# Sampled attention of a hybrid decoder layer: value products of the selected blocks moved ahead of the local and dilated scores

## The chip, the cores and the metric

The kernel runs on one core of a Trainium2 chip. The metric is the time of one execution on the device, in microseconds (us). Engines are called TensorE (PE; its weight loads PEld), VectorE (DVE), ScalarE (ACT), GpSimd (POOL) and SyncE (SP, which issues most transfers).

## What is computed

One decoder layer (`DEPTH = 1`) is applied to a prompt of 512 tokens and to 8 sampled sequences of 4 new tokens each, which have 4096 tokens of cached keys and values:

```python
x = x + 0.5 * swiglu(rms_norm(x, g0), ffn_in0, ffn_out0)
mix, states = token_mixer(rms_norm(x, g1), ...)
x = x + mix @ w_out
x = x + 0.5 * swiglu(rms_norm(x, g2), ffn_in1, ffn_out1)
```

The change concerns a part of `token_mixer` for the 8 sampled sequences alone. For them three attentions are computed, all as a masked softmax of scaled scores times values:

- the **selected blocks**: every token of a sequence has 8 blocks of 64 cached tokens, chosen by the scores of compressed keys; `slc_attend` is `softmax(q @ k[blocks] * SCALE) @ v[blocks]`, 6 query heads over 2 key/value heads;
- the **local window**: the last 512 tokens, same heads;
- three **dilated windows** (width 128, 512, 2048; every 1st, 4th, 16th token), 2 heads each, mixed by their softmax denominators.

The results are gated, concatenated with the pooled part and multiplied with `w_out`.

## The kernel before

The program is written by hand, one instruction stream per engine, with semaphores between them. The order in each stream is the order in the source; nothing reorders it. It runs the compressed caches, the first feed-forward block, the input projection, the prompt's attention, then the sampled attention (from about 953 to 1116 us), the output projection and the second feed-forward block.

The sampled attention is a loop over the 8 sequences `b`, in the streams of five engines:

- **GpSimd** gathers the rows of the selected blocks (`load_slc`, L740 and L743): nine gathers per sequence, into one of two buffers (`KV[b % 2]`). The gathers of sequence `b + 2` are issued when `slc_values(b)` is done (`pva`). **SyncE** loads the local and dilated windows (`load_wd`) two sequences ahead, when both value blocks of the sequence before in that buffer are done (`pva`, `pvb`).
- **VectorE** packs the gathered keys of each of the 4 tokens into a tile of 80 rows (`pack(b, t)`, L2160), two packs (0 and 1) ahead in the sequence before, two (2 and 3) at the start; there are two pack buffers, so pack `t` waits until the tile two before it is turned. It forms the maximum of the selected scores (`shift_a`, L2190 to L2192) and of the local and dilated scores (`shift_b`, L2201 to L2207), the reciprocals of the sums (L2216; L2224 and L2225), and sets up the queries of the next sequence (`pads`). In the kernel before the sums L2224 and L2225 stand at the end of the turn and wait for the exponentials `expb`.
- **TensorE** transposes everything ("turns", all recorded on L1188): keys as tiles T0 to T3 (selected, from the packs) and T4 to T7 (local and dilated), the exponentials as EA and ES (selected), EW (local) and ED (dilated), and the finished results as F. The turned tiles go through three banks of PSUM in the order of the table `TURN`; turn `n` waits until turn `n - 3` was copied out. It also does the products: `token_scores` (scores of the selected blocks, L1225 to L1229), `scores(b, 4)` to `scores(b, 7)` (local and dilated, L1205, L1208, L1211 to L1215), `slc_values` (L1242, L1246) and `wd_values` (L1258 to L1264).
- **ScalarE** copies each turned tile out of PSUM (L1593), takes the exponentials (`exps_a`, L1606; `exps_b`, L1611 and L1613), and scales the results out of PSUM: L1643 and L1644 for local and dilated, L1671 (four copies, into the one buffer `OEA`) for the selected blocks.

The order in TensorE's stream before, for sequence `b`: T1, T2, T3; EW of `b - 1`; `token_scores(b)`; ED of `b - 1`; T4; `wd_values(b - 1)`; T5, scores 4, T6, scores 5, T7, scores 6; F of `b - 1`; scores 7; EA and ES of `b`; T0 of `b + 1`; `slc_values(b)`.

So the local and dilated value products run one sequence late, and the selected ones run at the end of their own.

Of the kernel before, what the change touches and what calls it, by code (L numbers as in the profile page):

```python
# [18 lines left out]
ALU = mybir.AluOpType  # L19
ACT = mybir.ActivationFunctionType  # L20
AX = mybir.AxisListType

P = 128
D = 1024
KD = D // P
TP, NB, TS = 512, 8, 4
# [140 lines left out]
def build(nc, I, O):  # L167
    ctx = ExitStack()
    with ctx:
# [252 lines left out]
        turned_keys = lambda x: KTT[x] if x < 4 else KTW[x % 2]  # L422
        EA, EW, ED = DEC[:, 5120:5600], DEC[:, 5600:6112], DEC[:, 6112:6592]
        ETS = DEC[:, 6720:6848]
        OEA, OEB, VN, ETD = DEC[:, 6592:6720], DEC[:, 7104:7488], DEC[:, 7616:8128], DEC[:, 8128:9280]

        ZEROS = DEC[:, 5600:9280]
        etd = lambda g, j: ETD[:, (4 * g + j) * P:(4 * g + j + 1) * P]
# [32 lines left out]
        for b in range(NB + 1):  # L461
            names = [("T", b, x) for x in range(1 if b else 0, 4)] if b < NB else []
            names += [("EW", b - 1), ("ED", b - 1)] if b else []
            names += [("T", b, x) for x in range(4, 8)] if b < NB else []
            names += [("F", b - 1)] if b else []
            names += [("EA", b), ("ES", b)] if b < NB else []
            names += [("T", b + 1, 0)] if b + 1 < NB else []
            for name in names:
                TURN[name] = len(TURN)

        def turn_bank(name):
            return PS[:, TURN[name] % NRB, :]
# [291 lines left out]
        def _(pe):  # L764
# [416 lines left out]
            def turns(name, tiles, w, end=None):  # L1181

                n = TURN[name]
                if n >= NRB:
                    pe.wait_ge(sa["copied"], n - NRB + 1)
                for y, tile in enumerate(tiles):
                    rows, cols = tile.shape
                    mm = pe.transpose(turn_bank(name)[0:cols, y * w:y * w + rows], tile, ident[0:rows, 0:rows])  # L1188
                mm.then_inc(sa["turn"], 1)

            def keys(b, x):
                if x < 4:
                    pe.wait_ge(sa["pack"], 4 * b + x + 1)
                elif x == 4:
                    pe.wait_ge(ld_wd[b % 2], 96 * (b // 2 + 1))
                tiles, w = cached(b, x)
                turns(("T", b, x), tiles, w)
# [68 lines left out]
            def back(b):  # L1266

                pe.wait_ge(sa["oea"], b + 1)
                pe.wait_ge(sa["oeb"], b + 1)
                turns(("F", b), [OEA] + [OEB[:, g * P:(g + 1) * P] for g in range(3)], P)  # L1270

            def exps_w(b):
                pe.wait_ge(sa["expb"], b + 1)
                turns(("EW", b), [EW[:, j * P:(j + 1) * P] for j in range(4)], P)

            def exps_d(b):
                turns(("ED", b), [ED[:, j * P:min(480, (j + 1) * P)] for j in range(4)], P)
# [3 lines left out]
            for b in range(NB + 1):  # L1281
                if b < NB:
                    keys(b, 1)
                    keys(b, 2)
                    keys(b, 3)
                if b:
                    exps_w(b - 1)
                if b < NB:
                    token_scores(b)
                if b:  # L1290
                    exps_d(b - 1)
                if b < NB:
                    keys(b, 4)
                if b:
                    wd_values(b - 1)
                else:
                    pe.wait_ge(pa["oq0"], QT_TILES)
                    pe.wait_ge(pa["oq1"], QT_TILES)
                if b < NB:
                    keys(b, 5)  # L1300
                    scores(b, 4)
                    keys(b, 6)
                    scores(b, 5)
                    keys(b, 7)
                    scores(b, 6)
                if b:
                    back(b - 1)
                if b < NB:
                    scores(b, 7)
                    pe.wait_ge(sa["expa"], b + 1)  # L1310
                    turns(("EA", b), [EA[:, SEL7 * j:SEL7 * j + SEL7 + TS] for j in range(4)], P)
                    turns(("ES", b), [EA[:, SC1:SC1 + P]], P)
                    if b + 1 < NB:
                        keys(b + 1, 0)
                    slc_values(b)


            pe.wait_ge(sa["ex"], 1)
# [31 lines left out]
        def _(act):  # L1350
# [240 lines left out]
            def copied(name, dst, src):  # L1591
                act.wait_ge(sa["turn"], TURN[name] + 1)
                return act.activation(dst, src, ACT.Copy)  # L1593
# [28 lines left out]
            for b in range(NB + 1):  # L1622
                if b < NB:
                    for x in range(1 if b else 0, 4):
                        keys_copied(b, x)
                if b:
                    name = ("EW", b - 1)
                    copied(name, ETW[:, :, :].rearrange("p j c -> p (j c)"), turn_bank(name)).then_inc(sa["copied"], 1)
                    name = ("ED", b - 1)
                    ps = turn_bank(name)  # L1630
                    for g in range(2):
                        copied(name, diagonal(ETD[:, g * 512 + 32:g * 512 + 32 + 4 * (P + 1)]),
                               ps[:, g * P + 32:g * P + 40].rearrange("p (h t) -> p t h", h=2))
                    copied(name, ETN[:, 0, :], ps[:, 2 * P:3 * P])
                    copied(name, ETN[0:96, 1, :], ps[0:96, 3 * P:4 * P]).then_inc(sa["copied"], 1)
                if b < NB:
                    exps_a(b)
                    keys_copied(b, 4)
                    keys_copied(b, 5)
                if b:  # L1640
                    act.wait_ge(sa["pvb"], b)
                    act.wait_ge(sa["rib"], b)
                    act.activation(OEB[0:24, 0:P], PS[0:24, 7, 0:P], ACT.Copy, scale=RIB[0:24, :])  # L1643
                    act.activation(OEB[32:40, :], PS[32:40, 7, P:4 * P], ACT.Copy, scale=RIB[32:40, :])\  # L1644
                        .then_inc(sa["oeb"], 1)
                if b < NB:
                    keys_copied(b, 6)
                    keys_copied(b, 7)
                if b:
                    name = ("F", b - 1)  # L1650
                    ps = turn_bank(name)
                    copied(name, OP[:, b - 1, 0, :].rearrange("p (n t) -> p t n", t=TS),
                           ps[:, 0:P].rearrange("p (t n) -> p t n", t=TS)[:, :, 0:6])
                    copied(name, OP[:, b - 1, 1, :], ps[:, P:P + 24])
                    copied(name, OD[:, b - 1, :, :], ps[:, P:4 * P].rearrange("p (g n) -> p g n", g=3)[:, :, 32:40])\
                        .then_inc(sa["copied"], 1)
                if b < NB:
                    name = ("EA", b)
                    R = SEL7 + TS
                    copied(name, ETA[0:R, :, :].rearrange("p j c -> p (j c)"), turn_bank(name)[0:R, :])\  # L1660
                        .then_inc(sa["copied"], 1)
                    name = ("ES", b)
                    copied(name, ETS, turn_bank(name)[:, 0:P]).then_inc(sa["copied"], 1)
                    if b + 1 < NB:
                        keys_copied(b + 1, 0)
                    exps_b(b)
                    act.wait_ge(sa["pva"], b + 1)
                    act.wait_ge(sa["ria"], b + 1)
                    for t in range(TS):
                        r = slice(32 * t, 32 * t + 6)  # L1670
                        last = act.activation(OEA[r, :], PS[r, 6, t * P:(t + 1) * P], ACT.Copy, scale=RIA[r, :])  # L1671
                    last.then_inc(sa["oea"], 1)


            act.wait_ge(sa["pva"], NB)
# [19 lines left out]
        def _(dve):  # L1695
# [498 lines left out]
            def shift_b(b):  # L2194
# [11 lines left out]
                link(V.tensor_reduce(MXB[:, 2:3], MXB[:, 0:2], AX.X, ALU.max))  # L2206
                V.tensor_scalar(NBB, MXB[:, 2:3], -SCALE, None, ALU.mult).then_inc(sa["nbb"], 1)  # L2207

            pads(0)
            dve.wait_ge(ld_mask, 16)  # L2210
            for b in range(NB):
                pack(b, 2)
                pack(b, 3)
                shift_a(b)
                dve.wait_ge(sa["expa"], b + 1)
                V.reciprocal(RIA, SUA).then_inc(sa["ria"], 1)  # L2216
                if b + 1 < NB:
                    pack(b + 1, 0)
                    pack(b + 1, 1)
                shift_b(b)  # L2220
                if b + 1 < NB:
                    pads(b + 1)
                dve.wait_ge(sa["expb"], b + 1)
                link(V.tensor_reduce(SUB[:, 2:3], SUB[:, 0:2], AX.X, ALU.add))  # L2224
                V.reciprocal(RIB[0:40, :], SUB[:, 2:3]).then_inc(sa["rib"], 1)  # L2225
            dve.wait_ge(sa["copied"], len(TURN))
            link(V.tensor_tensor(OP[:, :, :, :], OP[:, :, :, :], GW[:, :, 1:3, :], ALU.mult))
            link(V.tensor_tensor(OA, OA, OP[:, :, 0, :], ALU.add))
# [72 lines left out]
```

## Time and profile before

| | |
|---|---|
| median of 3 runs | 1597.9 us (1595.86 to 1598.83) |
| the profiled execution: its own time | 1598.45 us |
| its span, first to last instruction | 1596.6 us |
| TensorE busy | 1486.3 us (93%) |
| VectorE, ScalarE, GpSimd busy | 728.4 us (46%), 553.3 us (35%), 173.8 us (11%) |
| granted TensorE clock, mean | 0.96 of full speed |

Busy times are those of the whole span. In the rows further below, "idle before" an instruction is the time for which its engine did nothing ahead of it, and the arrow names the instruction whose end released it. In the chain of waits each line is the piece of work that the end waited for at that time. A granted clock of 1.00 is 2.4 GHz, 0.50 is 1.2 GHz; a value between is the mean of a stretch with both.

### The profile page before, as it was taken

The numbers are of one execution on the slowest core, as the hardware profiler recorded it, in microseconds if no ns is written. First come the engines' busy times: TensorE is split into PE (matmuls) and PEld (weight loads), VectorE is DVE, ScalarE is ACT, GpSimd is POOL, SyncE is SP. The second block draws the span as 40 slices with busy tenths as digits, with TensorE's granted clock in tenths as the row PEclk, the third lists the DMA queues.
The fourth block names the chain that finished last, engine by engine and source line by source line (L and its number), as shares of the span: only waits on it lengthen the run. The fifth ranks groups of instructions, "written<-read, shape, count | busy, mean of one in ns | idle before, by whom it ended". The sixth has DMA issues, their size and how long they took to land.

```text
span 1596.6 us, 29276 instructions
## 1 busy us (share of the span) xinstructions
PE 1486.3 (93%) x12329; PEld 1373.7 (86%) x12331; DVE 728.4 (46%) x1197; ACT 553.3 (35%) x906; POOL 173.8 (11%) x194
## 2 busy tenths in 40 slices
PE   2999999999999999999988978887889999999998
PEld 2788879999999999999875656776879999999998
DVE  4789975334323346345445553332663333233331
ACT  2443443223133422333424555555234432122211
POOL 4334200000000000000051005440000000000000
PEclk9999999999999999999968997888889999999999
DMA  8654413435344454242313008883213333133331
GB/s 244 232 191 165 153 52 119 145 131 162 128 154 158 122 175 138 77 165 82 110 45 92 3 27 237 242 240 116 58 49 94 91 89 109 54 96 88 89 109 56
DMA packets 192413, 195.00 MB, mean 122 GB/s; under 512 B 10902, under 2 KB 172509, under 8 KB 191773
## 3 DMA queue, kind: packets, MB, share of 16 engines
q1 hardware_dynamic: 171045, 111.64, 23.4%
q0 software_dynamic: 16928, 81.76, 15.5%
q8 instruction: 66, 1.08, 0.3%
q10 hardware_dynamic: 4352, 0.34, 0.2%
q14 instruction: 22, 0.18, 0.0%
HBM read 188.49 MB, written 31.40 MB: 138 GB/s over the span
## 4 chain that ended last, share of the span: by engine, by line
PE 86%; DVE 5%; ACT 3%; issue 2%; DMA 2%; POOL 2%; SPq 0%; ACTq 0%; DVEq 0%; POOLq 0%
PE PS L857 20%; PE PS L859 20%; PE PS L858 20%; PE PS L805 3%; PE PS L806 3%; PE PS L807 3%; PE PS L1188 3%; PE PS L1152 1%; PE PS L1263 1%; PE PS L1134 1%; PE PS L1208 1%; PE PS L837 1%; PE PS L1113 1%; DVE QTR L1834 1%; DMA BIG<-in_cache_cmp_kv,IXC 1%
## 5 line engine op out<-in xcount | busy, mean ns | idle before, releaser
L857 PE MATMUL PS<-HNH,WHI 128*128 128x272 f32 x1408 | 408.2, 290 | 7.8 <-DVE HNL L1838 6.6
L858 PE MATMUL PS<-HNL,WHI 128*128 128x272 f32 x1408 | 406.3, 289 | 0.0
L859 PE MATMUL PS<-HNH,WLO 128*128 128x272 f32 x1408 | 405.8, 288 | 0.0
L857 PEld LDWEIGHTS PS<-HNH,WHI 128*128 128x128 f32 x1408 | 266.5, 189 | 11.6 <-issue 8.1
L859 PEld LDWEIGHTS PS<-HNH,WLO 128*128 128x128 f32 x1408 | 267.2, 190 | 0.0
L858 PEld LDWEIGHTS PS<-HNL,WHI 128*128 128x128 f32 x1408 | 267.1, 190 | 0.0
L1743 DVE TENSOR_TENSOR WLO<-WR,WHI 128x1024 fp32r<-128x1024 f32 (+3 forms) x144 | 192.4, 1343 | 156.9 <-ACT WHI L1367 156.1
L1367 ACT ACTIVATE WHI<-WR 128x1024 fp32r<-128x1024 f32 (+3 forms) x144 | 164.6, 1151 | 278.7 <-DMA WR<-in_ffn_in 129.9
L857 PE MATMUL PS<-HIDH,WHI 128*128 128x272 f32 x704 | 202.4, 287 | 0.0
L859 PE MATMUL PS<-HIDH,WLO 128*128 128x272 f32 x704 | 202.4, 287 | 0.0
L858 PE MATMUL PS<-HIDL,WHI 128*128 128x272 f32 x704 | 201.9, 287 | 0.0
L805 PE MATMUL PS<-PT,CW1H 128*128 128x512 f32 x256 | 104.8, 409 | 32.2 <-DVE PT L1761 32.2
L859 PEld LDWEIGHTS PS<-HIDH,WLO 128*128 128x128 f32 x704 | 132.5, 188 | 0.0
L858 PEld LDWEIGHTS PS<-HIDL,WHI 128*128 128x128 f32 x704 | 132.2, 188 | 0.0
L857 PEld LDWEIGHTS PS<-HIDH,WHI 128*128 128x128 f32 x704 | 132.0, 188 | 0.0
L1861 DVE TENSOR_TENSOR BIG<-GB,PS 128x544 f32 (+1 forms) x44 | 31.7, 721 | 209.1 <-PE PS L859 207.4
L806 PE MATMUL PS<-PT,CW1H 128*128 128x512 f32 x256 | 102.8, 402 | 0.0
L807 PE MATMUL PS<-PT,CW1L 128*128 128x512 f32 x256 | 102.3, 400 | 0.0
L1880 DVE SCALAR_TENSOR_TENSOR XT<-PS,XT 128x544 f32<-128x544 f32 x32 | 23.2, 724 | 158.5 <-PE PS L859 158.5
L1371 ACT ACTIVATE PT<-PR 128x1024 fp32r<-128x1024 f32 x64 | 66.3, 1057 | 76.2 <-DVE PR L1756 76.1
L805 PEld LDWEIGHTS PS<-PT,CW1H 128*128 128x128 f32 x256 | 49.4, 193 | 43.5 <-DVE PT L1761 32.7
L857 PE MATMUL PS<-WHI,HNH 128*128 128x324 f32 (+1 forms) x256 | 80.3, 314 | 2.8 <-PE PS L966 2.8
(381 smaller groups left out, 2341.8 us busy)
## 6 DMA issues: line engine op xcount, KB each, us to landing
WR<-in_ffn_in SPq DMA_DIRECT2D x88, 512.0 KB, 3.7
WR<-in_ffn_out SPq DMA_DIRECT2D x32, 704.0 KB, 4.3
out_dil_s<-in_cache_dil_kv POOLq DMA_DIRECT2D x8, 2044.0 KB, 9.1
WR<-in_w_in SPq DMA_DIRECT2D x14, 648.0 KB, 4.4
BIG<-in_cache_dil_kv SPq DMA_DIRECT2D x8, 512.0 KB
WR<-in_w_out SPq DMA_DIRECT2D x8, 512.0 KB, 3.8
out_dil_s<-in_cache_dil_kv POOLq DMA_DIRECT2D x8, 508.0 KB, 5.2
out_win_s<-in_cache_win_kv POOLq DMA_DIRECT2D x8, 508.0 KB, 5.2
```

What stands on the lines that cost most here:

```text
L805: pe.matmul(out, hi, pt[:, 0, j, :, c:c + 256], start=(q == 0 and x == 0), stop=False)
L806: pe.matmul(out, hi, pt[:, 1, j, :, c:c + 256], start=False, stop=False)
L807: mm = pe.matmul(out, lo, pt[:, 0, j, :, c:c + 256], start=False, stop=(q == 3 and x == 3))
L857: pe.matmul(out, a[0], b[0], start=first, stop=False)
L858: pe.matmul(out, a[0], b[1], start=False, stop=False)
L859: return pe.matmul(out, a[1], b[0], start=False, stop=last)
L1188: mm = pe.transpose(turn_bank(name)[0:cols, y * w:y * w + rows], tile, ident[0:rows, 0:rows])
L1367: act.activation(WHI[:, sl, 0:n], RAW[:, sl, 0:n], ACT.Copy).then_inc(w_hi, 1)
L1371: act.activation(PTX[X % 4][:, 0, :, :, 0:256], PTR[X % 4][:, 1, :, :, 0:256], ACT.Copy).then_inc(pt_hi, 1)
L1743: V.tensor_tensor(WLO[:, sl, 0:n], RAW[:, sl, 0:n], WHI[:, sl, 0:n].bitcast(F32), ALU.subtract)\
L1861: V.tensor_tensor(HIDF[:, row, :].rearrange("p a (h t) -> p (a h) t", h=2), GB[:, e % 2, :, :], PS[:, 4 * (e % 2) + 2:4 * (e % 2) + 4, 0:H ...
L1880: V.scalar_tensor_tensor(x, PS[:, 4 * (e % 2):4 * (e % 2) + 2, 0:HALF], 0.5, x, ALU.mult, ALU.add)\
```

## The change

Four edits, in the streams of TensorE, ScalarE and VectorE:

1. TensorE: ED of `b - 1` is turned right behind EW, ahead of `token_scores(b)`. EA and ES of `b`, T4 and `slc_values(b)` follow directly behind `wd_values(b - 1)`, ahead of T5 and scores 4; the end of the turn keeps scores 7 and T0 of `b + 1`. The table `TURN` gets the same order.
2. ScalarE: the copies of EA, ES stand behind L1643 and L1644, then those of T4 and T5, then the four copies of L1671, then those of T6 and T7.
3. `OEA` becomes two buffers, used in turns; F, which turns the results, still comes a sequence later.
4. VectorE: the sums of `b - 1` move from the end of the turn to between pack 2 and pack 3 of `b`.

```diff
-        OEA, OEB, VN, ETD = DEC[:, 6592:6720], DEC[:, 7104:7488], DEC[:, 7616:8128], DEC[:, 8128:9280]
+        OEA, OEB, VN, ETD = [DEC[:, 6592:6720], DEC[:, 6848:6976]], DEC[:, 7104:7488], DEC[:, 7616:8128], DEC[:, 8128:9280]
...
             names += [("EW", b - 1), ("ED", b - 1)] if b else []
+            names += [("EA", b), ("ES", b)] if b < NB else []
             names += [("T", b, x) for x in range(4, 8)] if b < NB else []
             names += [("F", b - 1)] if b else []
-            names += [("EA", b), ("ES", b)] if b < NB else []
             names += [("T", b + 1, 0)] if b + 1 < NB else []
...
-                turns(("F", b), [OEA] + [OEB[:, g * P:(g + 1) * P] for g in range(3)], P)
+                turns(("F", b), [OEA[b % 2]] + [OEB[:, g * P:(g + 1) * P] for g in range(3)], P)
...
                 if b:
                     exps_w(b - 1)
+                    exps_d(b - 1)
                 if b < NB:
                     token_scores(b)
-                if b:
-                    exps_d(b - 1)
-                if b < NB:
-                    keys(b, 4)
                 if b:
                     wd_values(b - 1)
...
                 if b < NB:
+                    pe.wait_ge(sa["expa"], b + 1)
+                    turns(("EA", b), [EA[:, SEL7 * j:SEL7 * j + SEL7 + TS] for j in range(4)], P)
+                    turns(("ES", b), [EA[:, SC1:SC1 + P]], P)
+                    keys(b, 4)
+                    slc_values(b)
                     keys(b, 5)
...
                     scores(b, 7)
-                    pe.wait_ge(sa["expa"], b + 1)
-                    turns(("EA", b), [EA[:, SEL7 * j:SEL7 * j + SEL7 + TS] for j in range(4)], P)
-                    turns(("ES", b), [EA[:, SC1:SC1 + P]], P)
                     if b + 1 < NB:
                         keys(b + 1, 0)
-                    slc_values(b)
...
                     exps_a(b)
-                    keys_copied(b, 4)
-                    keys_copied(b, 5)
...
                 if b < NB:
+                    name = ("EA", b)
+                    R = SEL7 + TS
+                    copied(name, ETA[0:R, :, :].rearrange("p j c -> p (j c)"), turn_bank(name)[0:R, :])\
+                        .then_inc(sa["copied"], 1)
+                    name = ("ES", b)
+                    copied(name, ETS, turn_bank(name)[:, 0:P]).then_inc(sa["copied"], 1)
+                    keys_copied(b, 4)
+                    keys_copied(b, 5)
+                    act.wait_ge(sa["pva"], b + 1)
+                    act.wait_ge(sa["ria"], b + 1)
+                    for t in range(TS):
+                        r = slice(32 * t, 32 * t + 6)
+                        last = act.activation(OEA[b % 2][r, :], PS[r, 6, t * P:(t + 1) * P], ACT.Copy,
+                                              scale=RIA[r, :])
+                    last.then_inc(sa["oea"], 1)
                     keys_copied(b, 6)
                     keys_copied(b, 7)
...
+            def sums_b(b):
+                dve.wait_ge(sa["expb"], b + 1)
+                link(V.tensor_reduce(SUB[:, 2:3], SUB[:, 0:2], AX.X, ALU.add))
+                V.reciprocal(RIB[0:40, :], SUB[:, 2:3]).then_inc(sa["rib"], 1)
...
                 pack(b, 2)
+                if b:
+                    sums_b(b - 1)
                 pack(b, 3)
...
-                dve.wait_ge(sa["expb"], b + 1)
-                link(V.tensor_reduce(SUB[:, 2:3], SUB[:, 0:2], AX.X, ALU.add))
-                V.reciprocal(RIB[0:40, :], SUB[:, 2:3]).then_inc(sa["rib"], 1)
+            sums_b(NB - 1)
```

## Rows read from the trace of the kernel before

**Rows 1.** The instructions of line 2201: count, ns min/median/max, first and last start.

```profile
L2201 DVE TENSOR_TENSOR DEC<-PS,VV x8: 545/549/551, 970.3 to 1102.3; 40x384 f32<-40x384 f32 x8
```

**Rows 2.** Two periods as stretches: length; busy PE, PEld, DVE, ACT, POOL; clock; DMA.

```profile
1008.25:1027.27 19.02, 16.79 (x171) 13.82 (x170) 6.11 (x27) 10.21 (x30) 8.09 (x9) 0.82 0.86 237
1027.27:1045.72 18.45, 15.94 (x171) 12.91 (x170) 6.11 (x27) 10.19 (x30) 8.16 (x9) 0.91 0.85 245
```

**Rows 3.** The chain of waits, 1012 to 1052: start, us, what.

```profile
1017.14 1.90 PE PS L1188 x8
1019.04 0.23 PE PS L1258
...
1027.74 0.40 ACT DEC L1593
...
1028.55 1.08 PE PS L1242 x32
1029.63 0.22 PE PS L1246 x8
...
1030.53 0.69 ACT DEC L1613 x2
...
1034.45 1.23 PE PS L1225 x8
...
1036.17 0.60 PE PS L1188 x4
...
1037.42 0.30 PE PS L1258
...
1040.22 0.59 PE PS L1188 x4
...
1041.67 0.44 PE PS L1188 x4
1042.10 0.89 PE PS L1208 x8
```

**Rows 4.** The timeline, 1031 to 1042: start, us, engine, line, idle before.

```profile
1031.50 1.04 DVE L2160 COPY GB<-WR 80x256 f32<-80x256 f32 x4
...
1032.05 1.34 PE L1188 MATMUL PS<-CO,GB 80*128 80x80 f32 x8 [1.77 <-DVE GB L2160]
...
1033.18 0.87 PEld L1188 LDWEIGHTS PS<-CO,DEC 128*128 128x128 f32 x4
...
1034.49 0.60 ACT L1593 ACTIVATE DEC<-PS 128x512 f32<-128x512 f32 x1 [0.25 <-PE PS L1188]
...
1037.92 0.19 ACT L1606 ACTIVATION_READ_ACCUMULATOR DEC<-PS,SA 128x1 f32 x1
...
1041.40 0.34 ACT L1643 ACTIVATE DEC<-PS,SA 24x128 f32<-24x128 f32 x1
...
1041.75 0.57 ACT L1644 ACTIVATE DEC<-PS,SA 8x384 f32<-8x384 f32 x1
```

**Rows 5.** Stretches of one us with the granted clock, columns as in rows 2.

```profile
1012.20:1013.20 1.00, 0.18 (x1) 0.19 (x2) 0.96 (x5) 0.96 (x4) 0.89 (x1) 0.50 0.58 94
...
1018.20:1019.20 1.00, 1.00 (x7) 0.67 (x8) 0.07 (x1) 0.95 (x5) 0.89 (x1) 0.60 0.95 217
...
1036.27:1037.27 1.00, 0.92 (x8) 0.69 (x7) 0.92 (x3) 0.48 (x4) 0.76 (x1) 1.00 1.01 258
```

**Rows 6.** The timeline behind the last sequence, 1106 to 1114.

```profile
1106.12 1.46 ACT L1671 ACTIVATE DEC<-PS,SA 6x128 f32<-6x128 f32 x4
...
1107.60 1.06 ACT L1593 ACTIVATE DEC<-PS 128x512 f32<-128x512 f32 x5
...
1108.71 0.85 PE L1258 MATMUL PS<-DEC 96*32 96x384 f32 x1 [1.35 <-ACT DEC L1593]
...
1113.40 0.64 PE L1264 MATMUL PS<-VV,DEC 128*32 128x128 f32 x2
```

**Rows 7.** The chain of waits in the first period, 961 to 979.

```profile
967.51 8.04 DMA BIG<-in_cache_slc_kv,IXH
```

More of the change, by code:

```diff
@@ L1657, in _ @@
                 if b < NB:
[L1658 to L1663, printed above, removed]
                     if b + 1 < NB:
@@ L1666, in _ @@
                     exps_b(b)
[L1667 to L1672, printed above, removed]
             act.wait_ge(sa["pva"], NB)
```

## The prediction

> **What bounds the kernel now.** On the page TensorE is busy 93% of the span, but the change touches only the sampled attention, eight sequences between 953 and 1116 us, so what counts is which wait ends last there. The last vector work on the scores (L2201) gives the pace: eight times from 970.3 to 1102.3, seven periods of 18.86 us on average [rows 1]. The stretch view shows two of them: 19.02 us at a mean granted clock of 0.82, and 18.45 us at 0.91 [rows 2]. TensorE is busy 16.8 and 15.9 us of them, no other engine over 10.2, so this loop is a TensorE queue with a few waits in it. I call S the moment at which a sequence's last scores (L1215) are done; in the period whose timeline I follow S is 1027.27, the start of the second stretch, and the next is 1045.72, its end.
>
> The chain of waits [rows 3] shows the path. From S, VectorE forms the maximum of the local and dilated scores (L2201 to L2207), ScalarE takes the two exponentials until 1031.22, VectorE sums them (L2224, L2225) and only then packs the next keys (L2160, from 1031.50); TensorE turns them at 1032.05 [rows 4]. That is S+4.78. TensorE is not empty meanwhile: it turns the exponentials of the selected blocks and key tiles and does the value products (L1242, L1246) that the change moves. It idles 1.77 us only [rows 4]. After S+4.78 come transposes, token scores at 1034.45, the dilated exponentials turned, a wait for ScalarE's copies, the local and dilated value products (1037.42 to 1040.22), and 5.5 us of scores without a pause [rows 3].
>
> **The change part by part**, for one period.
>
> *S to the keys.* Pack 2 now stands ahead of the sums, but pack 3 stays behind them, and so behind the exponentials. It starts at S+4.23, where pack 2 did (1031.50), and its keys are turned at S+4.78: unchanged. Ahead of that TensorE has keys 0, 1 and 2 alone, under 1.5 us. The value block cost nothing here, as this wait hid it, and it leaves: the idle part grows from about 2 us to over 3. What the early pack 2 gains is filled by the transposes of the dilated exponentials, which now stand before the token scores. Keys 3 cost about 0.8 (half of the 1.34 of eight, and a fifth tile), the two groups of exponentials 0.87 each at the half clock of that stretch [rows 4]: token scores at S+7.3, against S+7.2 before. +0.1. They take 1.72 (1034.45 to 1036.17) [rows 3] and end at S+9.0.
>
> *Local and dilated value products.* The copies that they wait for now run beside the token scores. The wait goes, with the two groups of transposes in front of it: 1036.17 to 1037.42, 1.25 us; in the longer kind of period it was 1017.14 to 1019.04, 1.90 us, as the transposes ran at half clock [rows 3, 5]. Mean 1.58, less the 0.1: **-1.5**. They still cost 2.80. The new wait behind them, on the exponentials of the selected blocks, costs nothing: those are ready 1.9 us after the token scores (L1606 ends at 1038.11 [rows 4]). Without that cover it would be these 1.9 us.
>
> *The selected blocks* are now on the path in full. When the local and dilated products end, ScalarE is first in line for their two scaled copies (L1643, L1644: 0.34 and 0.57, about 1.0 with the start) [rows 4]; then it copies the turned exponentials, 0.81 from the start of that copy to the first value product (1027.74 to 1028.55) [rows 3]. That makes 1.85, of which TensorE fills 1.0 with transposes. Then the products, 1.08 and 0.22 [rows 3]. **+3.15**. Lower bound, if the scaled copies don't hinder: five transposes of 0.11, a start of 0.1 and 0.81, so 2.75 in all; upper bound: the transposes ahead of ScalarE's three pieces in series, 3.7.
>
> *The result's copies.* L1671's four copies (1.46 us [rows 6]) ran between the exponentials and the key copies, beside TensorE's gap. Now they stand between the copies of tiles 5 and 6. Tile 5's copy ends 1.3 us behind the value products (transposes 0.59, start 0.1, copy 0.60); 1.46 and a copy of 0.60 more make 3.4. TensorE would want tile 6 at 0.59+0.86+0.44+0.89+0.11 = 2.9 [rows 3, 4]. **+0.55**, between 0 (they overlap) and 1.46 (all of it).
>
> *Queues.* GpSimd's gathers two sequences ahead are released by the value products, some 6 us earlier in the period. No pack on the path of these two periods waited for a gather, so this is worth nothing there. SyncE's loads wait for both value blocks, and the later one stays where it was. The second OEA buffer is space only.
>
> Sum of a period: -1.5 + 3.15 + 0.55 = **+2.2 us**; seven: +15.4.
>
> *First sequence.* Its value block can't hide either: 1.1 for five transposes at half clock, 0.81, 1.30 and 0.55, less the two groups of key transposes (0.88) under the copies: 2.9 us. The next keys were held by the gather of the newest rows until 975.55 [rows 7], 1.1 us later than 970.3+4.23, so 1.1 of them cost nothing: +1.8. *End.* The last sequence loses L1671's 1.46 us between its exponentials and the copies of L1593 that start at 1107.60 [rows 6]; transposes take about half of that time anyway: -0.7.
>
> Total +16.5 us on the profiled execution's 1598.45 us: 1615. The median of the runs shown, 1597.9, is 0.5 lower, far inside what a measurement of this kernel can tell from no change (0.2%, 3.2 us).
>
> **Rivals.**
>
> *The clock stays down longer, slower still.* The granted clock is 0.50 at 1012.2, after the idle part, and back at 1.00 near 1019; one period on it is 1.00 by 1036.3 [rows 5]. The idle part now grows, and so does the row of transposes behind it; the value products may then run at half clock. Their price is seen at the end: 1108.71 to 1114.04, 5.3 us for the products that take 2.8 otherwise [rows 6, 3]. Up to +2.5 us a period, seven times 17.5: 1632. For it: the longer gap. Against: the clock has come back by these products in both periods. The Trainium skill, "TensorE: Matmul & The Clock Gate", section "HAM oscillation — how this bites in real kernels", tells of a loop in which every turn starts cold because of its wait; the trace agrees in that both turns here start their transposes cold. By that rule the stretch behind a longer gap is the colder one, and this rival's time holds. Chance 0.2.
>
> *The new waits overlap better.* Both at their lower bounds: -1.5 + 2.75 + 0 = +1.25 a period, 8.8 in seven, and 1 at the ends: 1608. Chance 0.12.
>
> *Faster: the clock holds at 2.4 GHz.* Place: from the keys at S+4.78 to the local and dilated products. Three groups of transposes would take 1.25 us instead of 2.5 and the token scores 0.86 instead of 1.72; the products would begin when ScalarE has copied, at about S+7.1 and not 9.0: -1.9 a period. It decides where the rest adds less than 1.9, so with the bounds of the last rival: 1.25 - 1.9 = -0.65, seven times -4.6, and +0.8 at the ends: 1594.7. Against it: the clock falls where TensorE idles [rows 5], and that part grows. Chance 0.04.
>
> *It changes nothing:* the time stays if the chain from S to the keys shrinks by 2.2 us for what is taken off ScalarE and VectorE. But the chain starts at S and runs in series on free engines [rows 3]; L1671 and the sums stand behind its exponentials, not in them. Chance 0.04.
>
> **How the numbers follow.** Forecast 0.6 at 1615; better overlap 0.12 at 1608; the clock 0.2, up to 1632; nothing or faster 0.08. The costs between their bounds give +1.25 to +3.65 a period, 1608 to 1625. The range, 1605 to 1629, holds these and most of what the clock may add; the two small cases and the end of the clock's are left out, under 0.2. Faster by over 0.2% 0.04, within 0.2% 0.04, slower 0.92.
>
> **What would show it.** Right: L2201 to L2201 about 21 us; pack 3 and its keys still 4.2 and 4.8 us behind L2201, with TensorE idle for over 2 us before them; no idle ahead of L1258; idle of some 0.8 us ahead of L1242, put down to L1593, and of 0.5 ahead of the second L1208, with L1671 just before on ScalarE. Wrong: L1242 within 1 us of the last L1264; a clock of 1.00 at the token scores (the faster rival); L1258 to L1264 over 4 us (the clock rival); packs on the path that wait for a gather, which I have no term for.

## The result, and the profile after

The changed kernel takes 1616.3 us in the median (1613.1 to 1618.4, 4 runs) against 1596.9 for the kernel before (1595.4 to 1598.8, 4 runs): a ratio of 1.0119, interval 1.0097 to 1.0141. The forecast was 1615. The profiled execution has a span of 1615.4 us, 18.8 more than before. All of it lies in the sampled attention: from GpSimd's memset (L755) to the first gating product (L2227, L2231 here) are 162.2 us before and 182.4 after, and 1.4 of these 20.2 us come back elsewhere.

The edits shift line numbers: L1593 of before is L1591 here, L1606 is L1604, L1643/L1644 are L1639/L1640, L1671 is L1655, L2160 is L2159 and L2201 is L2200. TensorE's lines in question kept theirs.

The instructions of L2200, which give the pace as in [rows 1] (columns: count, ns min/median/max, first and last start):

```profile
L2200 DVE TENSOR_TENSOR DEC<-PS,VV x8: 549/550/550, 973.7 to 1121.0; 40x384 f32<-40x384 f32 x8
```

Seven periods in 147.3 us: 21.05 us each, against 18.86. One by one (from the starts of L2200 in the timeline) they are 21.2, 20.9, 20.7, 20.6, 20.5, 22.2 and 21.4; before, they were 19.6, 18.4, 19.0, 18.5, 19.1, 18.4 and 19.1. Two of the changed kernel's as stretches, columns as in [rows 2]; the first of these is the fifth period, the second is the longest, the sixth:

```profile
1057.00:1077.52 20.52, 15.52 (x172) 12.81 (x171) 5.87 (x27) 10.29 (x30) 8.36 (x9) 0.92 0.83 220
1077.52:1099.70 22.18, 17.19 (x172) 13.70 (x171) 5.87 (x28) 10.28 (x30) 3.90 (x4) 0.85 0.81 203
```

TensorE does the same work in 15.5 us, where the period is 2 us longer than the shorter kind of before (18.45 us, with 15.94 of work [rows 2]): the added time is time in which it waits. In the longest period it is busy 1.7 us more for the same instructions, at a clock of 0.85. That is the clock and no wait.

The chain of waits of the fourth period, with S at 1036.42 (columns as in [rows 3]):

```profile
1036.42 0.55 DVE DEC L2200
...
1039.64 0.69 ACT DEC L1611 x2
...
1040.62 0.50 DVE GB L2159 x2
...
1041.16 2.72 PE PS L1188 x13
1043.88 0.91 PE PS L1225 x8
1044.79 0.21 PE PS L1227 x7
1045.00 0.04 PE PS L1229 x7
1045.04 0.13 PE PS L1259
...
1047.71 0.36 ACT DEC L1639
1048.09 0.57 ACT DEC L1640
...
1048.68 0.16 ACT DEC L1591
...
1049.49 1.08 PE PS L1242 x32
1050.58 0.22 PE PS L1246 x8
1050.80 0.59 PE PS L1188 x4
...
1052.68 0.91 PE PS L1208 x8
1053.60 0.61 ACT DEC L1591
...
1054.25 1.16 PE PS L1208 x8
```

Read against [rows 3, 4]: pack 3 starts at S+4.20 and the keys behind it are turned at S+4.74, as before. Then 13 transposes stand in one block, and the token scores run straight into the local and dilated products, which begin at S+8.6 and not at S+10.15. They end at 1047.69. From there the chain is on ScalarE, first on the pair L1639, L1640 and only then on the copy of the turned exponentials, until the value products at 1049.49. Last, the chain leaves TensorE once more, between the two groups of L1208, for the copy of tile 6. Ahead of it ScalarE ran L1655, as the timeline shows, together with the two idles of TensorE in the gap behind S:

```profile
1039.80 0.50 PE L1188 MATMUL PS<-CO,GB 80*128 80x80 f32 x4 [2.86 <-DVE GB L2159]
...
1041.16 0.80 PE L1188 MATMUL PS<-CO,GB 80*128 80x80 f32 x4 [0.87 <-DVE GB L2159]
...
1052.10 1.47 ACT L1655 ACTIVATE DEC<-PS,SA 6x128 f32<-6x128 f32 x4
...
1054.25 1.16 PE L1208 MATMUL PS<-DEC 128*128 128x128 f32 x8 [0.56 <-ACT DEC L1591]
```

The gap now stands open for 3.7 us, where 1.77 us were idle [rows 4]. The clock in the same period, in slices of 1 us:

```profile
1040.40:1041.40 1.00, 0.24 (x2) 0.24 (x3) 0.67 (x4) 0.56 (x2) 0.91 (x1) 0.76 0.99 221
1041.40:1042.40 1.00, 1.00 (x8) 1.00 (x8) 0.00 (x0) 0.13 (x1) 0.00 (x0) 0.50 1.05 238
...
1044.40:1045.40 1.00, 1.00 (x30) 0.79 (x23) 0.21 (x2) 0.09 (x1) 0.00 (x0) 1.00 0.92 221
```

It falls to 0.50 (1.2 GHz) at the end of the gap and is back in the middle of the token scores. In the longest period it came back about 3 us later in the period: from the start of the token scores (1084.98) to the end of L1264 (1090.39) it took 5.4 us there, and 3.8 us here.

The half clock is not longer than before, though. In slices of 0.25 us, it lasts 3.4 us in some periods and 6.8 us in the others, in both kernels: 3.4 in the second, fourth and sixth period of before and in the third, fourth and fifth of the changed kernel, 6.8 in the other four of each. One of either kind, first of the kernel before, then of the changed one:

```profile
1032.64:1036.06 3.42, 3.42 (x33) 2.38 (x33) 0.00 (x0) 1.86 (x4) 2.58 (x3) 0.50 0.83 228
1012.16:1019.00 6.84, 5.98 (x47) 4.59 (x48) 2.22 (x9) 4.02 (x14) 5.16 (x6) 0.50 0.86 211
...
1040.92:1044.34 3.42, 3.17 (x17) 2.49 (x21) 0.19 (x1) 1.60 (x7) 0.39 (x1) 0.50 1.03 235
1081.88:1088.71 6.83, 6.45 (x51) 4.67 (x53) 1.41 (x7) 2.62 (x9) 0.54 (x1) 0.50 0.86 185
```

So periods are compared like with like: the three with the shorter half clock are 20.59 us in the mean, against 18.43 before.

### The profile page after: what moved, and what is told of

It reads as the page before. It is cut to its first block, busy times and chain, and to the rows that moved or that the text cites. A ratio compares the mean times of both kernels' runs of the same rounds, so it can differ in the third digit from the quotient of the medians.

```text
span 1615.4 us, 29276 instructions
## 1 busy us (share of the span) xinstructions
PE 1484.5 (92%) x12329; PEld 1372.0 (85%) x12331; DVE 727.8 (45%) x1197; ACT 554.9 (34%) x906; POOL 176.5 (11%) x194
## 3 DMA queue, kind: packets, MB, share of 16 engines
q1 hardware_dynamic: 171045, 111.64, 23.4%
q8 instruction: 66, 1.08, 0.3%
## 4 chain that ended last, share of the span: by engine, by line
PE 85%; DVE 7%; ACT 3%; issue 2%; DMA 2%; POOL 1%; SPq 0%; ACTq 0%; DVEq 0%
PE PS L857 20%; PE PS L859 19%; PE PS L858 19%; PE PS L805 3%; PE PS L806 3%; PE PS L807 3%; PE PS L1188 2%; PE PS L1152 1%; PE PS L1263 1%; PE PS L1208 1%; PE PS L1134 1%; PE PS L1113 1%; PE PS L837 1%; DVE QTR L1833 1%; DMA BIG<-in_cache_cmp_kv,IXC 1%
```

## The experiments

Two questions were open. Are the terms of the sum real, that is, does each disappear when its cause is taken away? And how much of the time is the clock's? The period below is (last start minus first start)/7 of L2200's counterpart in one profile of each kernel. All ratios are to the kernel before, run on the same chip in turn with the variant; between variants the ratios are the safer comparison. The names that begin with `a_` are the changed kernel with one thing more, those with `b_` the kernel before with a part of the change.

| kernel | median us | ratio (95% interval) | period us |
|---|---|---|---|
| before | 1596.9 to 1599.4 | | 18.86 |
| changed | 1616.3 | 1.0119 (1.0097 to 1.0141) | 21.05 |
| a_oeb | 1615.7 | 1.0101 (1.0086 to 1.0117) | 20.6 |
| a_oea | 1613.7 | 1.0093 (1.0075 to 1.0111) | 20.3 |
| a_both | 1609.9 | 1.0071 (1.0058 to 1.0084) | 20.4 |
| a_fill | 1619.9 | 1.0132 (1.0117 to 1.0147) | 21.3 |
| a_fill2 | 1604.3 | 1.0034 (1.0022 to 1.0046) | 19.1 |
| a_both_fill | 1595.6 | 0.9987 (0.9970 to 1.0003) | 17.9 in six of seven |
| b_ed | 1596.8 | 0.9984 (0.9973 to 0.9995) | 18.7 |
| b_ed_pack | 1597.8 | 0.9993 (0.9982 to 1.0003) | 19.1 |
| b_ed_pack_oea | 1589.4 | 0.9949 (0.9931 to 0.9966) | 17.9 |
| b_fill | 1588.2 | 0.9934 (0.9922 to 0.9946) | 17.6 |
| b_fill2 | 1583.9 | 0.9901 (0.9885 to 0.9917) | 17.1 |
| b_best | 1583.0 | 0.9897 (0.9881 to 0.9913) | 17.0 |

### ScalarE's two pieces in the changed kernel

`a_oeb` takes the pair for the local and dilated results out of the way of the turned exponentials:

```diff
 # ScalarE
-                if b:
-                    act.wait_ge(sa["pvb"], b)
-                    act.wait_ge(sa["rib"], b)
-                    act.activation(OEB[0:24, 0:P], PS[0:24, 7, 0:P], ACT.Copy, scale=RIB[0:24, :])
-                    act.activation(OEB[32:40, :], PS[32:40, 7, P:4 * P], ACT.Copy, scale=RIB[32:40, :])\
-                        .then_inc(sa["oeb"], 1)
...
                     copied(name, ETS, turn_bank(name)[:, 0:P]).then_inc(sa["copied"], 1)
+                if b:
+                    act.wait_ge(sa["pvb"], b)
...
+                if b < NB:
                     keys_copied(b, 4)
```

> The changed kernel, with ScalarE's two scaled copies of the local and dilated results (the pair L1639, L1640) moved behind the copies of the turned exponentials of the selected blocks. If the 1.80 us from the end of the local and dilated products to the first product of the selected blocks are ScalarE's queue (my step), they fall to about 1.4 and a period to about 20.2 us: some 3 us less in the whole, 1613. If the wait is TensorE's own transposes or the clock, nothing moves: 1616. If the later copy of tile 4 is what is late next, the scores of tile 4 show an idle and the gain is given back.

`a_oea` takes the four copies of the selected results out of the way of tile 6:

```diff
 # ScalarE
                     keys_copied(b, 5)
+                    keys_copied(b, 6)
+                    keys_copied(b, 7)
                     act.wait_ge(sa["pva"], b + 1)
                     act.wait_ge(sa["ria"], b + 1)
...
                     last.then_inc(sa["oea"], 1)
-                    keys_copied(b, 6)
-                    keys_copied(b, 7)
```

> The changed kernel, with the four copies of the selected results (L1655) moved behind the copies of tiles 6 and 7. My step says that they hold tile 6's copy and make TensorE idle 0.56 to 0.65 us ahead of the second group of L1208, eight times: 4.5 to 5 us less, 1611.5. The rival, that the wait would only move to tile 7, to the turned results or to the end of the period, gives 1616.

Both waits went where they were expected to go. The chain of waits of `a_oea`, in one of its periods:

```profile
1063.21 1.23 PE PS L1225 x8
1064.43 0.41 PE PS L1227 x6
1064.85 0.07 PE PS L1229 x7
...
1070.82 0.59 PE PS L1188 x4
...
1072.70 0.89 PE PS L1208 x8
1073.60 0.11 PE PS L1188
1073.71 0.90 PE PS L1208 x8
```

The second L1208 follows the first without a stop; from 1070.82 to the start of the next L2200 (1076.20) are 5.4 us, where the changed kernel takes 6.2 (1050.80 to 1057.00). Against the changed kernel's shorter kind the period fell by only a little of that, from 20.5 to 20.45 in its later ones, because the token scores above take 1.71 us and not 1.16. In `a_oeb` the chain shows the other wait gone:

```profile
1068.12 1.23 PE PS L1225 x8
1069.35 0.22 PE PS L1227 x7
...
1072.24 0.58 PE PS L1188 x4
...
1073.66 1.08 PE PS L1242 x32
```

The way from the products' end to the first product of the selected blocks is 1.42 us and was 1.80; the token scores take 1.49. So the terms are of the right size, and the clock takes the gain back: it returns later, counted from S, when there is less waiting. It is back at S+7.8 to S+8.1 in the three shorter periods of the changed kernel, at about S+8.6 in `a_oeb` and S+9.3 in `a_oea`, and from the second period on the half clock lasts 6.8 us in every period of both. In the whole, the median of `a_oea` is 2.6 us under the changed kernel's and that of `a_oeb` 0.6 (by the ratios 4 and 3 us); expected were 4.5 to 5, and 3. The intervals of the three ratios overlap, so it is the traces that show these two terms and not the times.

> The changed kernel with both of ScalarE's pieces moved, the pair of the local and dilated results and the four of the selected ones. Each alone took its wait away in place (0.4 and 0.6 us) but the undisturbed periods stayed at 20.45 to 20.5 us, as the token scores became slower. By the sum of waits this one would give 19.6 us a period, 1609; if the clock's return is what takes the gain back, it stays near 20.2 to 20.5 us, about 1612.

Together they gave 1609.9 us, which is the time of the expectation's first half (1609). Its periods do not agree with it: they start at 20.1 us and stay at 20.4 to 20.5 from the third on, the second half of the expectation. Waits of 1.0 us a period were taken away, and a period is 0.1 us shorter than the changed kernel's shorter kind; the clock is back at S+10.1. The gain comes from the longer kind: none of its periods is as long as the 20.9 to 22.2 of the changed kernel. All seven together are 4.7 us less; the other 2 us between the two profiles lie outside of them. The later periods of `a_oea`, `a_oeb` and `a_both` are all 20.4 to 20.5 us, whichever waits are gone.

### The clock

The gap of TensorE was filled with products of the identity with itself, in both orders. The diff is that of `a_fill`; `a_fill2` and `a_both_fill` have 11 and 3, `b_fill` 15 and 0, `b_fill2` 7 and 0 (both with the dilated exponentials turned early, as in `b_ed` below), `b_best` 1 and 4 (on top of `b_ed_pack_oea` below):

```diff
 # TensorE
+            def busy(b, n):
+                if b < 1:
+                    return
+                if b > 1:
+                    pe.wait_ge(sa["oeb"], b - 1)
+                for x in range(n):
+                    pe.matmul(PS[:, 7, 0:P], ident, ident, start=True, stop=True)
...
                     keys(b, 1)
+                    busy(b, 22)
                     keys(b, 2)
+                    busy(b, 6)
                     keys(b, 3)
```

> The changed kernel, with 22 and 6 products of the identity with itself (128 x 128) put into TensorE's idle part, ahead of keys 2 and ahead of keys 3; their result lands in a bank that is not read. They should last about as long as the idle part (0.11 us each) and add no term to the path. If the granted clock falls because TensorE idles there, it now stays at 1.00: the 13 transposes behind the gap take about 1.45 us and not 2.71, the token scores 0.86 and not 1.2 to 1.7, and the period falls from 20.5 to about 19.0: 10 us less, 1606. If the clock has nothing to do with the gap, the period stays or grows: 1616 or more. Two periods of the changed kernel lasted 21.4 and 22.2 us; by the clock reading they vanish as well.

> The changed kernel, filled again with products of the identity with itself, but half as many (11 and 3): the profile of the first filling shows 0.225 us for each, twice what I had taken, so that 6.3 us of them stood in 3.7 us of idle time and pushed the keys 2.4 us later. In that run all stretches ran at full clock: 13 transposes in 1.26 us, the token scores in 0.93. By the clock reading this one has periods of 21.29 - 2.4 = 18.9 us, 1603. If the first filling's period was set by something else, it stays above 20.5.

`a_fill` missed on the time, 1619.9 us for 1606, and settled the clock. Its chain of waits:

```profile
1041.98 4.95 PE PS L1285 x44
1046.93 0.28 PE PS L1188 x4
1047.21 1.38 PE PS L1285 x12
1048.59 1.26 PE PS L1188 x13
1049.85 0.68 PE PS L1225 x8
1050.53 0.20 PE PS L1227 x6
```

The 22 products are recorded as 44 and take 4.95 us, 0.225 each, so they are themselves the path. But behind them the 13 transposes take 1.26 us, where they took 2.72, and L1225 to L1229 take 0.93. All its periods are 21.28 or 21.29 us, to 0.01. With half as many, `a_fill2` has seven periods of 19.11 or 19.12 us, all alike, 1.4 us under the shorter kind of the changed kernel and 1.9 under the mean of its seven, and 1604.3 us in the whole: work that nobody reads saves 12 us.

> The changed kernel with both of ScalarE's pieces moved and the idle part filled (11 and 3). With the clock held, nothing should take back the two waits: 18.9 less 0.4 and 0.6, about 17.9 to 18.1 us a period, 1596. If it stays at 18.9, the waits were not on the path after all. What is left over the kernel before's order with the same filling is the price of the value block alone.

With the clock held, the two waits on ScalarE count in full: six of its seven periods are 17.88 or 17.89 us, 1.2 under `a_fill2`. The remaining one, the fifth, lasted 23.4 us, with 2.5 us of waiting for the rows that SyncE copies from the new tokens and a stretch at half clock behind it. The profiled execution took 1602.0 us; seven of the twelve lie between 1592.2 and 1596.5, five between 1600.8 and 1604.7, so a late transfer of this kind may stand in nearly half of them. Why it came late was not tried.

### The parts of the change without the move

> The kernel before, with one thing of the change alone: the dilated exponentials are turned ahead of the token scores. It isolates the gain term of the forecast, the wait and transposes ahead of the local and dilated products. By that term (1.58 a period, of which 0.44 to 0.87 of transposes of tile 4 stay here, less 0.1 for the longer row ahead of the token scores) a period gets 0.8 us shorter, seven times: 1591. If the order were paid back at the half clock, since the row of transposes gets longer, the time stays at 1597.

```diff
 # TensorE, the kernel before
                 if b:
                     exps_w(b - 1)
+                    exps_d(b - 1)
                 if b < NB:
                     token_scores(b)
-                if b:
-                    exps_d(b - 1)
```

The gain is there (0.9984, interval under 1), but small: the profile's periods alternate between 17.8 to 18.2 and 19.0 to 19.3 us. The shorter kind lost 0.2 to 0.6 us and not 0.8; the longer kind, but for the first (0.4), lost nothing and grew by up to 0.2. The expected 1591 was missed.

> The kernel before, with the dilated exponentials turned early and with the sums between packs 2 and 3: the change without its main part, the move of the value block, and without the move of the result's copies. If the move of the value block is the loss (+3.15 and +0.55 a period), this kernel is faster than before: pack 2 and its keys come 1.1 us earlier and lie in the gap, 0.5 us a period less than with the early turning alone, 1588 to 1591. If the sums between the packs were the loss, it is slower than before. ScalarE's copies of the selected results still stand before those of tiles 1 and 2 here and may hold the turning of the exponentials; then it is no faster than the early turning alone.

```diff
 # VectorE, on top
                 pack(b, 2)
+                if b:
+                    sums_b(b - 1)
                 pack(b, 3)
```

No different from before (0.9993). It is not the loss of the change, which is the point: the order of the packs and the early turning cost nothing, and the 19 us are the move's, its places on ScalarE included. As gains they had been overrated: 1588 to 1591 was expected.

> The kernel before with the dilated exponentials early, the sums between packs 2 and 3, and ScalarE's four copies of the selected results a sequence later, behind those of the dilated exponentials: the whole change without the move of the value block. If those four copies were what held this kernel's relative with the sums moved (18.3 and 19.3 us a period), it gives 17.8 and 18.8: 1594. If the clock takes each gain back, it stays at 1597.

```diff
 # ScalarE, on top
                     copied(name, ETN[0:96, 1, :], ps[0:96, 3 * P:4 * P]).then_inc(sa["copied"], 1)
+                    act.wait_ge(sa["pva"], b)
+                    act.wait_ge(sa["ria"], b)
+                    for t in range(TS):
+                        r = slice(32 * t, 32 * t + 6)
+                        last = act.activation(OEA[r, :], PS[r, 6, t * P:(t + 1) * P], ACT.Copy, scale=RIA[r, :])
+                    last.then_inc(sa["oea"], 1)
                 if b < NB:
                     exps_a(b)
...
                     exps_b(b)
-                    act.wait_ge(sa["pva"], b + 1)
-                    act.wait_ge(sa["ria"], b + 1)
...
-                    last.then_inc(sa["oea"], 1)
```

This is the change with everything but the move of the value block, and it takes 1589.4 us, 27 us less than the changed kernel and 0.5% less than before. Five of its periods are 17.5 to 17.6 us and two 18.9: the four copies, which stood before those of tiles 1 and 2 on ScalarE, had held the turning behind them. In `b_ed_pack` TensorE waits 0.51 us for ScalarE's copy in that row (at 1037.75), in the same place here (1034.39) it does not. The expectation, 1594, was short by 5 us.

> The kernel before with the dilated exponentials turned early, and 15 products of the identity with itself in TensorE's 1.77 us of idle time ahead of keys 2. If the clock is held by them, both kinds of period become one of about 17.0 to 17.4 us and not 18.2 and 19.2 in turn: 9 to 11 us less, 1587. If the idle time is too short to matter for the clock, nothing moves: 1597.

> The kernel before with the dilated exponentials turned early and 7 such products, about 1.6 us, in the 1.77 us of idle time (the 15 of the run before took 3.39 and pushed the keys 1.6 us later, period 17.68). By the clock reading 16.1 us a period, 20 us under the kernel before: 1577. If 7 do not hold the clock, 18.2 and 19.2 us in turn as without: 1597.

`b_fill` came to the expected time with a longer period than expected, as it overshot like `a_fill`: 30 records, 3.39 us, then the keys. `b_fill2` with 7 products has periods of 16.7 us, but for the first of 18.2, with 3.4 us at half clock in it, and one of 17.8, and 1583.9 us; 16.1 and 1577 were expected, and why the rest did not come is open. The periods of 16.7 are 2.0 us under the mean of `b_ed`: that is the clock's part in this order.

> The kernel before with all of the change but the move of the value block (dilated exponentials early, sums between the packs, ScalarE's four copies a sequence later), and 1 and 4 products in what is idle ahead of keys 2 and keys 3. If the clock holds: 15.8 us a period, 1575. If the gathers become the bound, which its relative without the filling waited for 0.8 to 1.3 us beside the path, the periods stay near 16.5.

1583.0 us: faster than both kernels, and not to be told from `b_fill2`. Its periods alternate between 16.0 to 16.5 and 17.4 to 17.7 us, though the granted clock does not fall in any of them. What is late now shows in the waits of VectorE ahead of the packs (L2169), and in those of TensorE, here in two of the long periods:

```profile
  DMA BIG<-in_cache_slc_kv,IXS: 11.3, 6
  DMA WR<-in_cache_slc_kv,IXS: 6.3, 4
  DMA BIG<-in_cache_slc_kv,IXH: 4.5, 4
...
1010.91 0.50 PE L1188 MATMUL PS<-CO,GB 80*128 80x80 f32 x4 [1.40 <-DVE GB L2169]
...
1047.38 0.66 PE L1188 MATMUL PS<-CO,WR 128*128 128x128 f32 x4 [1.32 <-DMA BIG<-out_slc_s]
```

VectorE waits 22 us for gathers in 14 places, where it waited 7.5 in 6 in the kernel before. Two larger waits of this kind reach TensorE: 1.40 us above, for a pack that waited for a gather, and 1.63 at 1078.83. The 1.32 us are another transfer's, SyncE's copy of the new rows. With the clock held, the loop has come down to its transfers in the long periods; that an earlier release of them would help was not tried.

## Why the prediction was right

*Result and sign.* 1615 forecast, 1616.3 measured; +16.5 on the profiled execution forecast, its own time 1617.2 against 1598.45, which is +18.7. By the medians the change is +19.4, 2.9 more than forecast; 1.6 of these do not show in the time, as the forecast started from 1598.45 and the median of the kernel before is 1596.9. That the two totals agree so closely is luck in part. The periods account for it; the ends were wrong.

*S to the keys: right.* Pack 3 and its keys stayed where they were (S+4.20, S+4.74), and TensorE's idle there is 3.7 us ("over 2"). `b_ed_pack` shows that the new order of packs and sums is not the loss.

*Local and dilated products, -1.5: right in the sum, by other parts.* The token scores started at S+7.5, 0.3 and not 0.1 later than before. But the clock came back during them, so that they took 1.16 and not 1.72 us. In the period above the products began 1.5 us earlier than in the shorter kind of before (S+8.6 against S+10.15), where the prediction's terms for that kind alone give 1.15. They took 2.65 us, and 2.80 before.

*Selected blocks, +3.15: right.* 1.80 us of waiting and 1.30 of products, 3.10. `a_oeb` showed the 0.4 us of it that are the pair's, in place.

*The result's copies, +0.55: right.* 0.6 us ahead of tile 6's scores, and gone in `a_oea`. From the end of the selected products to the next S are 6.2 us, where 5.5 were without them.

*The period, +2.2: right, 2.18 measured.* The fourth period against the shorter kind of before gives -1.5, -0.15, +3.1 and +0.7, which is 2.1, and it is 2.1 us longer (20.58 and 18.45). All three periods with the shorter half clock are 2.2 us longer than their like of before (20.59 and 18.43). The first grew by 1.6 (19.6 to 21.2), as a gather had held it before; the other three long ones by 2.4 (21.46 and 19.06), which is more because of the sixth. By the prediction's own sum, seven periods less the 1.1 us of that gather are +14.3; they are +15.3.

*The clock rival: not so, but for one period.* The text reckoned that behind a longer gap the half clock would last longer and reach the value products. TensorE's gap doubled, and the half clock lasts 3.4 us in three periods and 6.8 in four, as before. Only in the sixth did a long one begin late (at S+4.4, and at S+1.6 to S+2.7 in the others), so that it reached well into the local and dilated products: they took 3.7 us there and not 2.65, still under the 4 us that the text named as the sign, and the period is 1.1 us longer than the second and the seventh in the mean. The price of 2.5 us was that of the whole block at half clock, which no period had.

*The ends: wrong, in two steps.* The first sequence was put at +1.8 beyond the seven periods, and the end at -0.7. Measured from GpSimd's memset (954.0 before, 952.7 after) the first L2201/L2200 comes 4.7 us later and not 2.9.

The first step is a term left out. In a period the wait for the exponentials of the selected blocks costs nothing, because the local and dilated products of the sequence before cover it; the prediction names 1.9 us as its price without them. The first sequence has no such products, and TensorE idles 2.11 us for it, but its sum has no term for this wait. The second step is the clock. Behind that idle the selected products ran at half clock: the chain has 1.87 us for L1242 and 0.43 for L1246, where 1.08 and 0.22 were assumed. The two make 3.1 us. They don't show in full, in part because the kernel before had a wait of its own there: a pack on VectorE, held by a gather, kept its first L2201 0.87 us behind the scores.

The end gained nothing, 14.05 us from the last L2200 to the first gating product against 13.85: the copies of L1671 are gone, but the row of transposes behind a longer idle (4.0 us, and 1.4 before) took 1.98 us where it took 1.09. This is the clock step again: full-clock prices used where TensorE had just been idle. Of all that, +4.7, +15.3 and +0.2, the rest of the kernel gave 1.4 back, which no term foresaw and nothing here explains.

In the lines below the first is from the timeline of the kernel before, the second from that of the changed kernel, and the others are from its chain of waits:

```profile
969.85 0.49 DVE L2160 COPY GB<-BIG 80x256 f32<-80x256 f32 x2 [2.34 <-DMA BIG<-in_cache_slc_kv,IXS]
...
963.30 1.26 PE L1188 MATMUL PS<-CO,DEC 128*84 128x128 f32 x5 [2.11 <-ACT DEC L1604]
...
963.30 2.12 PE PS L1188 x9
965.41 1.87 PE PS L1242 x32
967.28 0.43 PE PS L1246 x8
...
1125.00 1.98 PE PS L1188 x8
```

*The rivals.* "The new waits overlap better" fell: both stood in the trace at their size. "The clock holds" did not happen by itself, but `a_fill2` made it happen: its period is 1.9 us under the mean of the changed kernel's seven (1.4 under the shorter kind), and -1.9 was the estimate. By that alone the changed kernel is still slower than before, by 0.25 us a period (19.11 and 18.86), where the text's +2.2 and -1.9 leave 0.3. With both waits gone as well (`a_both_fill`) it is level with the kernel before; the rival's 1594.7 us is what that kernel takes (1595.6).

The price of the move alone, with no play of the clock on either side: `a_both_fill` has 17.9 us a period, `b_fill2` 16.7, and `b_fill2` still has the pair and the four copies of ScalarE where they were before. That makes 1.2 us, against 2.2 with the two waits on ScalarE and the clock in play.

## What to carry to other kernels

Before a block is moved out of a wait, look at what that wait is for: if the block lies beside a chain on other engines that keeps its length, the block was free, and the wait stays behind as idle time while the block is paid in full. In a loop with one short stop per turn, sum the waits at the clock that the stretch behind the stop really has, and expect a wait that is taken away to come back in part as a clock that returns later. Where a stop can't be removed, a few products of no use in it can be worth more than the order of everything else: 12 to 14 us here, in `a_fill2`, `a_both_fill` and `b_fill2` against the same kernels without, but only 6 in `b_best`, where the transfers came next. And the first turn of a loop lacks what covers a wait in the others: it needs a sum of its own.

## What the runs showed of the hardware

In every period of the kernel before the granted clock fell to 1.2 GHz once. In the two that were looked at closely it fell in TensorE's idle of 1.77 us (at 1012.16) and 0.6 us behind it (1032.64), and it stayed there for 6.8 and 3.4 us, through a row of transposes that kept TensorE fully busy. In the changed kernel such a row of 13 takes 2.72 us; the same row at 2.4 GHz takes 1.26 (`a_fill`).

With waits of 0.4 and 0.6 us removed, the clock came back later after S, at S+8.6 (`a_oeb`), S+9.3 (`a_oea`) and S+10.1 (`a_both`) instead of about S+8; with the gap filled, the same two waits gave 1.2 us a period. In `a_fill` and `a_fill2`, where the clock did not fall in the loop, the periods repeat to 0.01 us; in `b_best` it did not fall either, and they alternate by over 1 us. The Trainium skill, "TensorE: Matmul & The Clock Gate", section "HAM oscillation — how this bites in real kernels", blames a slow loop on its wait, which cools the array in each turn. The runs agree as to the turn: with the gap filled the clock stays up. What the half clock costs here is 1.9 us of 21.0 in one order (`a_fill2`) and 2.0 of 18.7 in the other (`b_fill2`).

A product of two 128 x 128 float32 tiles takes 0.225 us at full clock and is recorded twice, a transpose of the same size 0.11 us [rows 3]: the filling was first sized from the transpose and was twice too long.
